# Prompts' relative bias applied as a factor after the exponential, in an encoder trunk on eight cores

### Which function is being tuned?

```python
def attend_prompt(q, k, v, table):
    ...
    dist = jnp.arange(CHUNK)[:, None] + pad - jnp.arange(BAND)[None, :]
    bias = table[:, jnp.clip(dist, -MAX_REL, MAX_REL) + MAX_REL].astype(jnp.float32)
    scale = HEAD_DIM ** -0.5
    def one_chunk(args):
        c, qb = args
        ...
        s = jnp.einsum('bqhd,bkhd->bhqk', qb, kb).astype(jnp.float32) * scale + bias
        s = jnp.where(valid[None, None, None, :], s, -1e30)
        p = jax.nn.softmax(s, axis=-1).astype(vb.dtype)
        return jnp.einsum('bhqk,bkhd->bqhd', p, vb)
```

### Which lines change?

For prompts, the bias matmul is dropped. Once, in the first tile at slot 34, the bias tables of kb 3 and 4 are turned by four matmuls, and their exponentials are written over the table in bfloat16. After the exponential of a unit with kb 3 or 4, VectorE multiplies its buffer by the matching factors in place. Values follow their scores by two rounds, not one, there are six buffers pT, and the steps behind attention (squares, scales, output projection, second norm) stand one slot later. The samples keep their bias matmul, from a small copy of the table. The scratch of the DMAs that GpSimd issues is set to 8192.

```diff
 NSLOTS = 66
 NCAST = 2
 NMIX = 14
+NPT = 6
 NEX = 10
 NDIR = 34
 SS1, R1, SS2, R2, SS3, R3, SSA, SL0, RL, SCA = (0, 4, 8, 12, 16, 20, 24, 28, 32, 36)
...
         if fst or len(out[-1]) == 3:
             out.append([])
         out[-1].append(i)
-    return out + [[]]
+    return out + [[], []]
 
 
 def plan_of(T, NS):
...
             put(19 + b if prompt else 24, "k", b)
     if prompt:
         for m in range(4):
-            put(39 + 4 * m, "sqA", m)
+            put(40 + 4 * m, "sqA", m)
     else:
         for sq in range(NS):
             for half in range(2):
...
     if not prompt:
         put(18, "state")
     for b in range(T["nb"]):
-        s = 39 + 4 * b if prompt else 56
+        s = 40 + 4 * b if prompt else 56
         put(s, "sca", b)
         put(s + 1, "yab", b)
         put(s + 2, "tA", b)
...
 
 
 def build(NSEQ, SEQ, NS, DSEQ=16):
-    nc = bass.Bass("TRN2", target_bir_lowering=False)
+    nc = bass.Bass("TRN2", target_bir_lowering=False, dynamic_dma_scratch_size=8192)
     dt = lambda n, s, k="ExternalInput", d=F32: nc.dram_tensor(n, s, d, kind=k).ap()
     xp = dt("x_prompt", [NSEQ * SEQ, D])
     xs = dt("x_sample", [NS * DSEQ, D])
...
         LAST.append(LAST[-1] + T["last"])
     GW = [8 * sum(T["last"] * T["nseg"] for T in tiles[:j]) for j in range(J + 1)]
     units = [units_of(T, NS) for T in tiles]
+    factored = lambda p, u: tiles[p]["kind"] == "p" and units[p][u][2] >= 3
+    FAC = [[0]]
+    for p in range(J):
+        for u in range(len(units[p])):
+            FAC[p].append(FAC[p][-1] + factored(p, u))
+        FAC.append([FAC[p][-1]])
     rounds = [rounds_of(T, NS) for T in tiles]
     plans = [plan_of(T, NS) for T in tiles]
 
...
         vext = sb("vext", [128, 8, 8, 66], BF16)
         ucb = sb("ucb", [128, 2, 512], BF16)
         y2 = sb("y2", [128, 2, 512], BF16)
-        pT = sb("pT", [128, 4, 512], BF16)
+        pT = sb("pT", [128, NPT, 512], BF16)
         ya = sb("ya", [128, 4, 512])
         yab = sb("yab", [128, 2, 512], BF16)
         xsb = sb("xsb", [128, 2, D], BF16)
         pT0 = sb("pT0", [128, 512], BF16)
         biasT = sb("biasT", [128, 8, 256], BF16)
+        biasS = sb("biasS", [128, 8, 16], BF16)
         biasN = sb("biasN", [64, 8, 64], BF16)
         scr = sb("scr", [128, 2, 512])
         gfin = sb("gfin", [128, D])
...
         s_x0, s_x1, s_x = ([sem("x%s%d" % (n, b)) for b in range(4)] for n in ("first", "second", ""))
         s_xt = [sem("xtmp%d" % b) for b in range(4)]
         s_ext, s_bias, s_gfin, g_mask, d_ident = sem("ext"), sem("bias"), sem("gfin"), sem("g_mask"), sem("d_ident")
+        g_bias, p_factor, a_factor, d_p = sem("g_bias"), sem("p_factor"), sem("a_factor"), sem("d_p")
 
 
         s_cast = [sem("cast%d" % i) for i in range(NCAST)]
...
             sem("g_" + n) for n in ("t1", "r1", "hist", "g1", "g2", "hp", "y2", "rl", "sql", "ta", "sa", "sca", "t2",
                                     "r2", "t3", "r3", "z", "w", "si", "yl"))
 
+        lag = lambda T: 2 if T["kind"] == "p" else 1
+        factor = lambda hg, kd: biasT[:].rearrange("p h c -> p (h c)")[:, (2 * hg + kd) * 512:(2 * hg + kd + 1) * 512]
         held = lambda i: hT[:, 2 + 4 * i:6 + 4 * i, :].rearrange("p r c -> p (r c)")
         fplace = lambda i: held(i) if i < NFW else fw[:, i % NFW, :]
         uv = lambda T, c: upre[:, c, 0:T["nseg"] * (3 + T["L"])].rearrange("p (s l) -> p s l", s=T["nseg"])
...
                 if ck[0] in "gu":
                     f = ck[1]
                     if s == 0:
+                        if j == 0:
+                            pe.wait_ge(a_factor, 4)
                         for b in range(nb):
                             wait_taken(pe, ("t2", j, b))
                     if j == J - 1 and f < NEX:
...
                 t = free(("s", p, u))
                 if T["kind"] == "p":
                     nk, kcol, qs, ncol = 128, ((4 * T["t"] + m - 4 + kb) % 8) * 128, slice(m * 128, (m + 1) * 128), 128
-                    col = {3: 128, 4: 0}.get(kb)
-                    bias = None if col is None else biasT[:, hg * 4:hg * 4 + 4, col:col + 128]
+                    bias = None
                 elif m < NS:
                     nk, kcol, qs, ncol = 128, kb * 128, slice(m * 16, m * 16 + 16), 16
-                    bias = biasT[:, hg * 4:hg * 4 + 4, 128:144] if kb == 3 else None
+                    bias = biasS[:, hg * 4:hg * 4 + 4, :] if kb == 3 else None
                 else:
                     nk, kcol, qs, ncol = 64, 512, slice(0, 64), 64
                     bias = biasN[:, hg * 4:hg * 4 + 4, :]
...
                         pe.wait_ge(m_taken[2], mn[2])
                     if m < NS:
                         pe.wait_ge(a_cv, 4 * m + kb + 1)
-                wait_taken(pe, ("s", p, u))
+                if factored(p, u):
+                    pe.wait_ge(d_p, FAC[p][u] + 1)
+                else:
+                    wait_taken(pe, ("s", p, u))
                 ov = o[:, 0:260].rearrange("p (h d) -> p h d", h=4)
-                pu = pT0[:] if T["kind"] == "p" and kb == 0 else pT[:, (UN[p] + u) % 4, :]
+                pu = pT0[:] if T["kind"] == "p" and kb == 0 else pT[:, (UN[p] + u) % NPT, :]
                 for jj in range(4):
                     i = pe.matmul(ov[0:w, jj, :], lhsT=pu[0:nk, jj * w:(jj + 1) * w],
                                   rhs=vext[0:nk, vb, hg * 4 + jj, 0:65], start=(fst and jj == 0), stop=(lst and jj == 3),
...
 
             def attention(p, T, i):
                 if i == 0:
-                    pe.wait_ge(g_mask, 1)
                     for c in range(4):
                         wait_taken(pe, ("in", p, 8 + c))
                         wait_taken(pe, ("in", p, 12 + c))
-                if i:
-                    for u in rounds[p][i - 1]:
+                if i >= lag(T):
+                    for u in rounds[p][i - lag(T)]:
                         values(p, T, u)
                 for u in rounds[p][i]:
                     if T["kind"] == "s" and u % 8 == 0 and u < 8 * NS:
...
                                   start=(k == 0), stop=(k == 7))
                 i.then_inc(m_filled[t], 1)
 
+            def factors():
+
+                pe.wait_ge(g_mask, 1)
+                for hg in range(2):
+                    for kd in range(2):
+                        pe.matmul(psF[2 * hg + kd][:], lhsT=turned[:], rhs=biasT[:, hg * 4:hg * 4 + 4, 128 - 128 * kd:256 - 128 * kd],
+                                  start=True, stop=True).then_inc(p_factor, 1)
+
             for p in range(J + 1):
                 for s in range(NSLOTS):
+                    if (p, s) == (0, 34):
+                        factors()
                     if p:
                         feed_forward(p - 1, s)
                     for kind, *a in mix(p, s):
...
                 U, t, m = UN[p] + u, bank(("s", p, u)), units[p][u][0]
                 wait_filled(a, ("s", p, u))
                 if T["kind"] == "p":
-                    if U >= 4:
-                        a.wait_ge(p_pv, U - 3)
+                    if U >= NPT:
+                        a.wait_ge(p_pv, U - NPT + 1)
                     if units[p][u][2]:
-                        a.activation(out=pT[:, U % 4, :], in_=psM[t][:], func=AF.Exp, scale=0.125).then_inc(m_taken[t], 1)
+                        a.activation(out=pT[:, U % NPT, :], in_=psM[t][:], func=AF.Exp, scale=0.125).then_inc(m_taken[t], 1)
                     else:
-
+                        if u:
+                            a.wait_ge(p_pv, UN[p] + u - 4)
+                        elif p:
+                            a.wait_ge(p_pv, UN[p])
                         sv = psM[t][:].rearrange("p (j q) -> p j q", j=4)
                         pv = pT0[:].rearrange("p (j q) -> p j q", j=4)
                         a.activation(out=pv[:, :, 0:64], in_=sv[:, :, 0:64], func=AF.Exp, scale=0.125)
...
                                      scale=0.125).then_inc(m_taken[t], 1)
                 else:
                     sv = psM[t][:].rearrange("p (j q) -> p j q", j=4)
-                    pv = pT[:, U % 4, 0:256].rearrange("p (j q) -> p j q", j=4)
+                    pv = pT[:, U % NPT, 0:256].rearrange("p (j q) -> p j q", j=4)
                     if m < NS:
                         a.wait_ge(g_z, u + 1)
                         a.activation(out=pv[:, :, m * 16:m * 16 + 16], in_=sv[:, :, 0:16], func=AF.Exp,
                                      scale=0.125).then_inc(m_taken[t], 1)
                     else:
-                        a.wait_ge(p_pv, U - 3)
+                        a.wait_ge(p_pv, U - NPT + 1)
                         a.activation(out=pv[0:64, :, :], in_=sv[0:64, :, 0:64], func=AF.Exp,
                                      scale=0.125).then_inc(m_taken[t], 1)
+
+            def factors():
+
+                a.wait_ge(g_bias, 1)
+                a.wait_ge(p_factor, 4)
+                for hg in range(2):
+                    for kd in range(2):
```

(27 more changed lines are left out.)

### Where does the old version spend its time?

The page is one execution under the profiler, slowest core; times in us unless marked ns, Lnnn a source line. Parts: engine busy times, 40 slices in busy tenths (PEclk is TensorE's granted clock), DMA queues, the critical chain, the costliest instruction groups (busy, mean ns, idle before and its releaser), DMA issues.

```text
span 3287.1 us, 58413 instructions; the slowest of 8 cores (3249.2 to 3287.1 us)
## 1 busy us (share of the span) xinstructions
PE 3097.1 (94%) x17964; PEld 1534.0 (47%) x18298; DVE 1614.8 (49%) x2422; ACT 1463.8 (45%) x2671; POOL 859.0 (26%) x1476
## 2 busy tenths in 40 slices
PE   5599899999999999999999999999999999999985
PEld 2244445454444545444444545445454544445443
DVE  4344354555546464554646455553645555454432
ACT  4235254362626345273625536263534626354241
POOL 5213222241312122141223223131322313132131
PEclk9888999999999999999999999999999999999997
DMA  9989985866565464665556474555647465563975
GB/s 166 165 181 174 196 193 118 215 167 168 163 179 174 125 209 132 194 180 163 173 156 200 123 208 145 169 176 159 199 127 216 136 179 168 161 189 102 273 221 188
DMA packets 198153, 569.45 MB, mean 173 GB/s; under 512 B 21528, under 2 KB 61024, under 8 KB 197856
## 3 DMA queue, kind: packets, MB, share of 16 engines
q1 hardware_dynamic: 123488, 431.60, 46.7%
q0 software_dynamic: 73056, 133.27, 16.7%
q10 hardware_dynamic: 1312, 0.81, 0.1%
HBM read 524.65 MB, written 68.24 MB: 180 GB/s over the span
## 4 chain that ended last, share of the span: by engine, by line
PE 87%; DMA 5%; issue 3%; ACT 2%; DVE 1%; POOL 1%; SPq 0%; ACTq 0%; DVEq 0%; POOLq 0%
PE psF L649 36%; PE psF L665 16%; PE psM L683 13%; PE psM L802 7%; PE psM L695 4%; PE psM L733 3%; DMA fw<-wsc 3%; PE psO L761 2%; PE psM L626 2%; PE psM L737 2%; PE psM L704 1%; DMA mw<-w_out 1%; PE psM L786 0%; DMA X<-x_prompt 0%; DVE X L1064 0%
## 5 line engine op out<-in xcount | busy, mean ns | idle before, releaser
L649 PE MATMUL psF<-ffnT,fw 128*128 128x512 bf16 (+1 forms) x5593 | 1281.2, 377 | 34.9 <-DMA fw<-wsc 25.6
L649 PEld LDWEIGHTS psF<-ffnT,fw 128*128 128x128 bf16 x5744 | 548.2, 99 | 650.8 <-issue 75.9
L665 PE MATMUL psF<-fw,hT 128*128 128x512 bf16 (+1 forms) x2772 | 652.3, 381 | 15.4 <-DMA fw<-wsc 5.2
L683 PE MATMUL psM<-actT,mw 128*128 128x512 bf16 (+1 forms) x2121 | 497.1, 374 | 14.9 <-DMA mw<-w_in 5.2
L665 PEld LDWEIGHTS psF<-fw,hT 128*128 128x128 bf16 (+1 forms) x2860 | 271.7, 98 | 336.1 <-issue 51.7
L845 ACT ACTIVATE scr<-psF 128x512 f32<-128x512 f32 (+1 forms) x374 | 214.0, 572 | 454.3 <-PE psF L649 452.6
L1056 DVE SCALAR_TENSOR_TENSOR hT<-scr,psF 128x512 bf16<-128x512 f32 (+1 forms) x374 | 247.0, 660 | 260.1 <-PE psF L649 223.5
L1050 DVE SCALAR_TENSOR_TENSOR scr<-scr,psF 128x512 f32<-128x512 f32 (+1 forms) x374 | 245.0, 655 | 222.1 <-ACT scr L845 221.6
L964 ACT ACTIVATE pT<-psM 128x512 bf16<-128x512 f32 x464 | 252.4, 595 | 204.1 <-PE psM L737 193.1
L683 PEld LDWEIGHTS psM<-actT,mw 128*128 128x128 bf16 x2176 | 208.7, 99 | 266.5 <-issue 41.4
L1251 POOL TENSOR_SCALAR st<-st 128x1 f32<-128x1 f32 (+1 forms) x195 | 50.3, 258 | 1040.8 <-ACT xsb L997 538.4
(11 more groups left out here) (168 smaller groups left out, 3431.6 us busy)
## 6 DMA issues: line engine op xcount, KB each, us to landing
fw<-wsc SPq DMA_DIRECT2D x502, 512.0 KB, 5.8
mw<-wsc SPq DMA_DIRECT2D x234, 512.0 KB, 6.0
y_prompt<-X POOLq DMA_DIRECT2D x64, 512.0 KB, 7.9
tmp<-x_prompt POOLq DMA_DIRECT2D x56, 512.0 KB, 7.0
X<-x_prompt POOLq DMA_DIRECT2D x56, 512.0 KB, 5.3
wsc<-fw SPq DMA_DIRECT2D x27, 512.0 KB, 9.9
fw<-wsc SPq DMA_DIRECT2D x32, 256.0 KB, 3.3
wsc<-mw SPq DMA_DIRECT2D x14, 512.0 KB, 10.2
```

The lines of the kernel that those rows point to most:

```text
L649: i = pe.matmul(psF[t][:, TS], lhsT=wv[:, f % 2, k, :], rhs=ffnT[:, k, TS], start=(k == 0), stop=(k == 7))
L665: i = pe.matmul(psF[t][0:nr, :], lhsT=hT[:, kf, b * 128:b * 128 + nr], rhs=wv[:, kf % 4, :], start=(kf == 0), stop=(kf == NF - 1))
L683: i = pe.matmul(psM[t][:, TS], lhsT=wv[:, m % 2, k, :], rhs=actT[:, k, TS], start=(k == 0), stop=(k == 7))
```

### How long did it take before?

| | before |
|---|---|
| time, median of 3 runs (lowest to highest) | 3377.44 us (3270.83 to 3781.53) |
| span of the profiled execution, slowest core | 3287.1 us |
| spans of the eight cores | 3249.2 to 3287.1 us |
| mean granted TensorE clock of the eight cores | 0.975 to 0.986 |
| TensorE busy (matmul) | 3097.1 us, 94% |
| VectorE busy | 1614.8 us, 49% |
| ScalarE busy | 1463.8 us, 45% |
| GpSimd busy | 859.0 us, 26% |
| DMA | 569.45 MB, mean 173 GB/s |

### What was expected?

The prediction took the kernel to be bound by TensorE, busy 94% of the span, with the chain of waits through its matmuls. It summed 3271 - 54 + 7 = 3224 us, between 3190 and 3322 us.

### What happened to the run time?

The kernel now needs 1.1% less time.

| | before | changed |
|---|---|---|
| time, median (lowest to highest) | 3342.98 us (3270.83 to 3781.53), 4 runs | 3233.16 us (3232.69 to 3236.46), 4 runs |
| profiled execution's span | 3287.1 us | 3231.3 us |
| TensorE busy | 3097.1 us, 94% | 3040.9 us, 94% |
| VectorE busy | 1614.8 us, 49% | 1718.8 us, 53% |

The changed kernel takes 0.9887 of the time of before, with a 95% interval of 0.9871 to 0.9903: 1.13% less, or 37 us of 3271. Some executions of the kernel before had one die at a lower clock, which lifts its median; the ratio leaves them out.

A forecast was written before the change was run, and what follows sets the result against it.

The forecast's parts named there:

- The removed term: On TensorE's chain of waits: 248 bias matmuls of 512 columns removed at 0.219 us each, 54 us less.
- The product on VectorE: 248 added products at 0.35 to 0.69 us, 87 to 171 us in all, each given a whole slot before TensorE reads.
- The way to a slower kernel: In-order VectorE holds feed-forward banks back by 0.69 us a product: 171 us added against 54, 3388 us; slower by over 2%: 0.09.
- the 7 us charged for everything else: Added to the time: 5 us for VectorE coming later to the feed-forward banks and 2 us for the table of factors.
- 5 us for VectorE coming late to the feed-forward banks: At the feed-forward banks: VectorE comes later to them, charged at 5 us.
- 2 us for the factors: The table of factors, charged at 2 us.
- the lag: Values a second round behind: little of its own to win, as TensorE waited only 5.0 us in all for the exponentials.
- The base of the forecast gain: Whole kernel before: 3271 us, the lowest of three times, which the profiled execution nearly matches, as the sum's start.

### Why the prediction came out as it did

The main cause of the measured 1.13% is the one that the prediction named. TensorE is busy 94% of the span, and 248 bias matmuls of 512 columns left it. What they were worth is read from the trace pass by pass. A prompt is the four passes in which its four tiles run; the time from the first feed-forward weight load of a pass to that of the next, as a median over eight cores and three prompts, adds up to 755.3 us a prompt before and 746.5 us changed, 8.8 us less, or 35 us in four prompts. With the new schedule (values two rounds behind, six buffers, the steps behind attention one slot later) in both kernels, leaving the bias matmuls out (and putting no product in) took 13.4 us off a prompt for 62 of them, 0.216 us each, 54 us for all 248. Of that, 4.6 us a prompt were given back, 18 us in all.

- **The removed term** was forecast as 54 us, at 0.219 us each. That is what the removal brought with the new schedule. In the kernel before, with nothing else changed, the same removal brought only 10.0 us a prompt, 40 us in all: part of the time that the bias matmuls filled had hidden waits. The largest of them, of the y transposes for y, went from 3.3 to 7.1 us on core 4. So the price of one matmul was right, and that all of it is freed held only with the other changes in place.
- **The product on VectorE**, put at 0.35 to 0.69 us, took 0.418 us. It was forecast to hide behind a slot of feed-forward matmuls, and did for the values that read it: TensorE waited for a product once, for 0.7 us. But without the products a prompt was 1.1 us shorter, since they stand ahead of the division that empties the values' bank psO; TensorE's wait for that division is 5.7 us in the changed kernel and 2.6 us without them (one core). The way to a slower kernel, at 3388 us, needed 0.69 us a product and all of that on the path, and neither happened. The Trainium skill, page "VectorE: DVE Perf Modes", section "The perf-mode tier table", has `tensor_tensor` at twice the rate for bfloat16 in SBUF and at the single rate for float32. This case agrees in direction: 0.418 us against 0.691 us for float32 of the same 128x512, that is 0.60 of it and not half.
- **The step that failed is the 7 us charged for everything else**: 5 us for VectorE coming late to the feed-forward banks and 2 us for the factors. 18 us were given back (13.4 - 4.6 = 8.8 us net a prompt), and not there: TensorE's waits for VectorE at the feed-forward banks psF went from 10.0 us to 7.2 us on core 4. The 2 us for the factors were not measured by themselves. The prediction priced the lag, took the shift by one slot as free, and put nothing at the three psM banks that the scores share with the output projection and the y transposes. The shift puts each projection that runs beside attention next to a round of three scores, so TensorE waits for VectorE's residual (0.2 to 0.3 us, 36 times, 8.5 us on core 4) and, at the transposes, for ScalarE's exponentials (up to 0.7 us, 24 times, 12.2 us). Neither wait is in the kernel before. With nothing but the shift changed there, a prompt was 4.1 us longer and both waits came.
- **How the 4.6 us divide depends on what is counted first.** With the schedule first, it costs 3.5 us a prompt, the removal brings 13.4 and the products cost 1.1. With the removal first, it brings 10.0, the schedule then costs 0.1, and the products 1.1. Both end at 8.8 us.
- **So the shift is not a mistake that can just be undone.** With the shift taken out of the whole change a prompt was 1.3 us longer, because values and y transposes then waited for the division (9.9 us on core 4, against 5.7 in the changed kernel) and for y (5.8 us, against none). Removing TensorE's work uncovers waits in either placement. One slot further still, a prompt was 3.0 us shorter than in the changed kernel, since the projection met two-unit rounds again.
- **The base of the forecast gain failed too, and by more.** 3224 us was forecast and 3233.16 us measured, inside the range of 3190 to 3322 us. It was worked out from the lowest time of before, 3271 us, as 47 us or 1.4%, and 37 us or 1.13% came. But the time given for the kernel before was the median, 3377.44 us. Against that, 3224 us claims 153 us or 4.5%, four times what the change brings, and 106 us of it are the distance between that median and the lowest time, which the change does not touch. To begin at 3271 us was right for the mechanism; the prediction should have said that its gain was meant against 3271 us.

The start stays open. Up to the first feed-forward weight load of the fifth pass (a median over the cores) the kernel took 759.5 us before and 749.9 us changed. That stretch holds a quarter of the removed matmuls, some 13 us, but it varied from 740.0 to 755.5 us among the other kernels, so nothing is read from it here. The 37 us rest on a lowest time of 3270.83 us; beside the experiments 21 of 32 executions of the kernel before took 3260 to 3270 us; against 3264 us, the middle of these, 3233.16 us would be some 31 us less. Nor was the smaller DMA scratch tried by itself.

### What carries over to other kernels?

Price a removed instruction by the distance between starts on the bounding engine, and then look up which buffers its neighbours share: time that it filled may have hidden a wait for a bank. Here the same 62 matmuls were worth 13.4 us or 10.0 us a prompt, by the plan around them. A shift of a plan by one slot is a change of its own, since it alters which rounds share the banks, and its sign can turn with the rest: 4.1 us a prompt longer in the kernel before, 1.3 us shorter in the changed one. Compare such variants pass by pass in the trace, where effects of 1 us repeat, when whole times differ by less than they scatter. Say which time a forecast gain is measured against.

### What did the runs show of the hardware?

- Most full passes repeat to some 0.1 us over cores and prompts: in the changed kernel most passes of a prompt's second and third tile took 186.6 us, and the longest 187.4 us. The first four passes together, from the first instruction to the fifth pass, took 740 to 760 us in the kernels traced (medians over the cores).
- In the kernel before, cores 0 and 1 of the profiled execution show 161 us near the start with a mean granted clock of 0.81, which the other six lack, and they are the two longest (3287.1 and 3284.4 us against 3249.2 to 3262.5 us).
- In the kernel with the steps behind attention two slots later, cores 4 and 5 show the same stretch (171 to 332 us) at 0.82 and 0.81, and have a mean clock of 0.973 and 0.974 against 0.982 to 0.986 on the others. They took 3242.6 and 3238.0 us, the other six 3190.6 to 3211.6 us. In both kernels it is two cores of a die and not all four.
- One float32 product of 128x512 took VectorE 0.691 us, and one all in bfloat16 0.418 us.
